# Homes for query, output and own tiles during the values, and products without a reader, in a two-block transformer kernel on eight cores

## The edit

Own tiles are asked for inside ffn1, when its tile 30 is done. The query has 14 homes of its own instead of 13, and 2 ring tiles instead of 3; the output has 3 homes and 5 ring tiles. Query loads are spread: 2 at the end of ffn1, 2 when in9 is done, 3 at in10, 2 at in11, 2 behind the third bias product (`gm_done` 3), 3 behind the maxima (`fmax_ok` 2). The output's loads are asked for at in12 instead of in8. VectorE copies `fqrow` before the low part of in10 and not after. TensorE gets 22 products of 256 columns at the beginning of the program, and 4 of 128 columns before each of the last four sums and before the folds; nothing reads them.

```diff
-AHEAD_FREE, AHEAD_X, AHEAD_LATE = 5, 2, 6
-AHEAD = AHEAD_FREE + AHEAD_X + AHEAD_LATE
+OWN_HOMES, SCORE_HOMES, HIDDEN_HOMES, X_HOMES, ROW_HOMES, KEY_HOMES = 5, 1, 1, 2, 2, 3
+AHEAD = OWN_HOMES + SCORE_HOMES + HIDDEN_HOMES + X_HOMES + ROW_HOMES + KEY_HOMES
+OWN_LOAD = 30
...
-OUT_RING = 6
+OUT_RING = 5
...
-        ahead = [arena[:, at:at + D] for at in (mix_at - 2 * D, mix_at - D, NKEY * SEQ - 6 * D, cand_at)]
+        ahead = [arena[:, at:at + D] for at in (mix_at - 2 * D, mix_at - D, cand_at, NKEY * SEQ - 6 * D, tops_at, scores_at)]
         ahead += [over("ahead_hT", [P, D], "hT_pad", 0, F32)[:, :]]
-        ahead += [x_flat[:, i * D:(i + 1) * D] for i in range(AHEAD_X)]
-        ahead += [arena[:, mix_at + i * D:mix_at + (i + 1) * D] for i in range(4)]
-        ahead += [early[:, 0, :], early[:, 1, :]]
+        ahead += [x_flat[:, i * D:(i + 1) * D] for i in range(X_HOMES)]
+        ahead += [arena[:, lin_at + i * D:lin_at + (i + 1) * D] for i in range(ROW_HOMES)]
+        ahead += [arena[:, i * D:(i + 1) * D] for i in range(KEY_HOMES)]
-        out_home = [xsn, xgain]
+        out_home = [x_own, xsn, xgain]
...
-                if n == mixed_at("in8"):
+                if n == mixed_at("in12"):
                     sp.wait_ge(sums_done, 6)
...
+            def hold_clock(n, bank, rows, cols):
+
+                for _ in range(n):
+                    nc.tensor.matmul(ps[:, bank, 0:cols.shape[1]], rows, cols, start=True, stop=True)
+
+            pe.wait_ge(set_ok, 1)
+            hold_clock(22, 3, scs[:, 0:P], scs[:, 0:SEQ])
...
             for i in range(PE_LAST):
                 n = 4 * PK - PE_LAST + i
+                hold_clock(4, 5, ident, ident)
                 pe.wait_ge(rows_in[n % GRING], 16 * (n // GRING + 1))
...
                 if i == PE_LAST - 2:
+                    hold_clock(4, 5, ident, ident)
                     pe.wait_ge(used, 4 * PK - PE_LAST)
...
+            nc.gpsimd.memset(scs[:, 0:SEQ], 0.0).then_inc(set_ok, 1)
...
+            pool.wait_ge(tile_done, plan["ffn1"][0] + OWN_LOAD)
+            for i in range(OWN_HOMES):
+                pool.dma_start(ahead[i], stream[plan["own_ahead"][0] + i]).then_inc(ahead_in, 16)
+            pool.wait_ge(ahead_in, 16 * OWN_HOMES)
             rows_wait(pool, "ffn1")
-            for i in range(AHEAD_FREE):
-                pool.dma_start(ahead[i], stream[plan["own_ahead"][0] + i]).then_inc(ahead_in, 16)
+            query_tiles(OWN_HOMES, SCORE_HOMES + HIDDEN_HOMES)
             pool.wait_ge(xn_ok, OWN_X)
             pool.wait_ge(small_done, GH + 3)
-            pool.wait_ge(ahead_in, 16 * AHEAD_FREE)
-            for i in range(AHEAD_FREE, AHEAD_FREE + AHEAD_X):
-                pool.dma_start(ahead[i], stream[n_tiles + i]).then_inc(ahead_in, 16)
+            pool.wait_ge(tile_done, mixed_at("in9") + 1)
+            query_tiles(OWN_HOMES + SCORE_HOMES + HIDDEN_HOMES, X_HOMES)
             pool.wait_ge(pq_done, FQ0_DONE)
-            for i in range(AHEAD_FREE):
-                pool.dma_start(ahead[i], stream[n_tiles + i]).then_inc(ahead_in, 16)
+            pool.wait_ge(tile_done, mixed_at("in10") + 1)
+            query_tiles(0, 3)
+            pool.wait_ge(tile_done, mixed_at("in11") + 1)
+            query_tiles(3, OWN_HOMES - 3)
             pool.wait_ge(og_ok, 1)
             nc.gpsimd.tensor_tensor(og, og, par("g_m"), ALU.mult).then_inc(og_g_ok, 1)
-            pool.wait_ge(tile_done, at("mix_in", 15) + 1)
-            for i in range(AHEAD_FREE + AHEAD_X, AHEAD):
-                pool.dma_start(ahead[i], stream[n_tiles + i]).then_inc(ahead_in, 16)
+            pool.wait_ge(gm_done, 3)
+            query_tiles(AHEAD - KEY_HOMES - ROW_HOMES, ROW_HOMES)
+            pool.wait_ge(fmax_ok, 2)
+            query_tiles(AHEAD - KEY_HOMES, KEY_HOMES)
...
-            split_lo(dve, "mix_in", 10)
             dve.wait_ge(tile_done, mixed_at("fq3") + 1)
             nc.vector.tensor_copy(fqrow, ps[:, 1, 0:P]).then_inc(qrow_ok, 1)
+            split_lo(dve, "mix_in", 10)
```

More of the change, by code:

```diff
@@ L324, in build @@
         causal = sb("causal", [P, 3, P], BF16)
-        (keysT, qhT, scs, scs2, tv, ti, cand, cand2, tops, topi, pa, pb, slot, kf, eq, ix, dots, gel, wexp, x_pT), peer_end = carve(
+        SPARE = 224
+        (keysT, qhT, scs, scs2, tv, ti, cand, cand2, tops, topi, pa, pb, slot, kf, eq, ix, dots, gel, wexp, _, x_pT), peer_end = carve(
             GRING * D, 2 * PH * NKEY, 2 * PH * OWN, 4 * NKEY, 4 * NKEY, 4 * PK, 4 * PK, 2 * PK * PK, 2 * PK * PK, 2 * PK, 2 * PK,
-            2 * PK, 2 * PK, 4 * PK, 4 * PK, 2 * PK * PK, 4 * PK, 2 * PK, 2 * PK, 2 * PK, KC * OWN)
+            2 * PK, 2 * PK, 4 * PK, 4 * PK, 2 * PK * PK, 4 * PK, 2 * PK, 2 * PK, 2 * PK, SPARE, KC * OWN)
         keysT = keysT.rearrange("p (i n) -> p i n", n=NKEY)
@@ L358, in build @@
         ahead_in = sem("ahead_in")
-        cand_at = GRING * D + 2 * PH * (NKEY + OWN) + 8 * NKEY + 8 * PK
-        assert 4 * PK * PK >= D
-        assert 13 * D <= mix_at - 2 * D and mix_end <= mix_at - 2 * D and peer_end <= NKEY * SEQ - 6 * D and 4 * D <= 2 * KC * L2
-        ahead = [arena[:, at:at + D] for at in (mix_at - 2 * D, mix_at - D, NKEY * SEQ - 6 * D, cand_at)]
+        scores_at = GRING * D + 2 * PH * NKEY
+        cand_at = scores_at + 2 * PH * OWN + 8 * NKEY + 8 * PK
+        tops_at = cand_at + 4 * PK * PK
+        lin_at = 4 * L2 + 2 * FALL + 3 * D
+        assert 2 * PH * OWN + 4 * NKEY >= D and 4 * PK * PK >= D and peer_end - KC * OWN - tops_at >= D
+        assert 4 * L2 + 2 * FALL >= KEY_HOMES * D and 9 * L2 >= ROW_HOMES * D
+        assert mix_end <= mix_at - 2 * D and peer_end <= NKEY * SEQ - 6 * D
+        x_flat = xT[:, :, :].rearrange("p a b -> p (a b)")
+        ahead = [arena[:, at:at + D] for at in (mix_at - 2 * D, mix_at - D, cand_at, NKEY * SEQ - 6 * D, tops_at, scores_at)]
         ahead += [over("ahead_hT", [P, D], "hT_pad", 0, F32)[:, :]]
-        x_flat = xT[:, :, :].rearrange("p a b -> p (a b)")
-        ahead += [x_flat[:, i * D:(i + 1) * D] for i in range(AHEAD_X)]
-        ahead += [arena[:, mix_at + i * D:mix_at + (i + 1) * D] for i in range(4)]
-        ahead += [early[:, 0, :], early[:, 1, :]]
+        ahead += [x_flat[:, i * D:(i + 1) * D] for i in range(X_HOMES)]
+        ahead += [arena[:, lin_at + i * D:lin_at + (i + 1) * D] for i in range(ROW_HOMES)]
+        ahead += [arena[:, i * D:(i + 1) * D] for i in range(KEY_HOMES)]
         assert len(ahead) == AHEAD
         own_home = dict(zip(OWN_ORDER, ahead))
-        out_home = [xsn, xgain]
+        out_home = [x_own, xsn, xgain]
         tile_done = sem("tile_done")
@@ L1171, in own_tile @@
                 if label in own_home:
-                    pe.wait_ge(ahead_in, 16 * AHEAD_FREE)
+                    pe.wait_ge(ahead_in, 16 * OWN_HOMES)
                     return v3(own_home[label], 512)
@@ L1352, in _ @@
                     between(k, t)
-            def hold_clock(n):
-                for _ in range(n):
-                    nc.tensor.matmul(ps[:, 3, 0:P], ident, ident, start=True, stop=True)
             swTv, pTv = v3(swT, P), pT.rearrange("p (g s n) -> p g s n", g=2, s=3)
@@ L1383, in _ @@
             last.then_inc(fpv_done, 1)
-            hold_clock(3)
+            hold_clock(3, 3, ident, ident)
             pe.wait_ge(y_ok, 1)
             nc.tensor.transpose(ps[:, 6, 0:P], yf, ident).then_inc(yt_done, 1)
-            hold_clock(4)
+            hold_clock(4, 3, ident, ident)
             pe.wait_ge(y_ok, 2)
@@ L1414, in _ @@
                 if c == 0:
-                    hold_clock(5)
+                    hold_clock(5, 3, ident, ident)
                     pe.wait_ge(res_ok, 1)
@@ L1431, in _ @@
                         else:
-                            pe.wait_ge(ahead_in, 16 * (AHEAD_FREE + AHEAD))
+                            pe.wait_ge(ahead_in, 16 * (OWN_HOMES + AHEAD))
                     w = ring[:, (first + i) % RING, :] if i < in_ring else ahead[i - in_ring]
@@ L1759, in _ @@
             rows_wait(act, "nsa_v_late")
-            act.wait_ge(set_ok, 1)
+            act.wait_ge(set_ok, 2)
             vzv = vz_hi[:, :, :].rearrange("p (t a q) n -> p t a q n", t=TT, q=2)
@@ L1959, in _, with query_tiles @@
                         last.then_inc(blk_ok, 1)
+            def query_tiles(first, count):
+                for i in range(first, first + count):
+                    pool.dma_start(ahead[i], stream[n_tiles + i]).then_inc(ahead_in, 16)
+            pool.wait_ge(tile_done, plan["ffn1"][0] + OWN_LOAD)
+            for i in range(OWN_HOMES):
+                pool.dma_start(ahead[i], stream[plan["own_ahead"][0] + i]).then_inc(ahead_in, 16)
+            pool.wait_ge(ahead_in, 16 * OWN_HOMES)
             rows_wait(pool, "ffn1")
-            for i in range(AHEAD_FREE):
-                pool.dma_start(ahead[i], stream[plan["own_ahead"][0] + i]).then_inc(ahead_in, 16)
+            query_tiles(OWN_HOMES, SCORE_HOMES + HIDDEN_HOMES)
             pool.wait_ge(xn_ok, OWN_X)
```

(18 more changed lines are left out.)

## The program it belongs to

```python
def second_block(x, ...):
    h_res = jnp.concatenate([meta, x], axis=1)
    hn = _rmsnorm(h_res, norm_mix[layer])
    z = hn @ w_in[layer]                       # "in", "q", "og", "fq" tiles
    mq, mk, mv, mo, mi, mf, fq, fk, fv, ff = jnp.split(z, splits, axis=-1)
    ...
    h_res = h_res + jnp.concatenate([y_m, y_f], axis=-1) @ w_out[layer]     # output tiles
    h_res = h_res[:, N_META:]
    return h_res + _peer(_rmsnorm(h_res, norm_ffn[layer]), ...)

def _peer(x, w_query, sub_keys, u_emb, v_emb):
    qh = (xb @ w_query).reshape(tb, PEER_HEADS, 2, PEER_HALF)               # query tiles
    scores = jnp.einsum('thpc,hpnc->thpn', qh, keys32)
    ...
    u = u_emb[ids]
    act = jax.nn.gelu(jnp.einsum('ted,td->te', u, xb), approximate=False)
    return jnp.einsum('te,ted->td', gate * act, v_emb[ids])                 # the last sums
```

## Baseline

| what | value |
|---|---|
| median of 3 runs | 950.64 us |
| the profiled execution, time and span | 951.41 us, 949.6 us |
| spans of the 8 cores | 939.0 to 949.6 us |
| mean granted TensorE clock of the cores | 0.921 to 0.930 |
| TensorE matmul busy | 792.5 us (83%) |
| VectorE, ScalarE busy | 677.9 us (71%), 477.0 us (50%) |
| DMA moved | 172.87 MB, mean 182 GB/s |
| DMA by slice of 23.7 us, from 689 us on | 237, 198, 281, 135, 218, 11, 282, 330, 310, 339, 159 GB/s |

### Its profile

How to read it: one execution, slowest core, us unless ns; L and a number is a source line. 1 busy time by engine, 2 the same in 40 slices (tenths; PEclk the granted TensorE clock), 3 DMA queues, 4 the chain that set the end, 5 groups by cost and what they waited for, 6 DMA issues and landing times.

```text
span 949.6 us, 16423 instructions; the slowest of 8 cores (939.0 to 949.6 us)
## 1 busy us (share of the span) xinstructions
PE 792.5 (83%) x6656; PEld 707.9 (75%) x6656; DVE 677.9 (71%) x1178; ACT 477.0 (50%) x818; POOL 110.9 (12%) x121
## 2 busy tenths in 40 slices
PE   4999999999999999999999999999999797600002
PEld 4877699999999998768889999999988455200000
DVE  3695468877888889954447988888766562496675
ACT  4565457655555667974747655556563432100000
POOL 0000000000000006200000000000011001077760
PEclk9999999999999999998999999999999798755555
DMA  8552255555555555243027555555576836099994
GB/s 286 172 191 96 68 177 171 185 182 194 182 189 188 183 177 153 90 154 113 1 93 233 182 191 184 186 191 181 192 237 198 281 135 218 11 282 330 310 339 159
DMA packets 48315, 172.87 MB, mean 182 GB/s; under 512 B 5520, under 2 KB 6928, under 8 KB 47984
## 3 DMA queue, kind: packets, MB, share of 16 engines
q1 hardware_dynamic: 35616, 126.19, 40.5%
q0 software_dynamic: 11808, 43.00, 13.9%
q10 hardware_dynamic: 816, 2.63, 1.0%
HBM read 170.62 MB, written 0.13 MB: 180 GB/s over the span
## 4 chain that ended last, share of the span: by engine, by line
PE 72%; DVE 8%; POOL 8%; DMA 6%; issue 4%; ACT 2%; POOLq 0%; DVEq 0%; SPq 0%; ACTq 0%
PE ps L592 10%; PE ps L594 10%; PE ps L593 10%; POOL arena L1983 7%; PE ps L622 6%; PE ps L620 6%; PE ps L621 6%; PE ps L1345 2%; DMA arena<-peer_v,ids 2%; PE ps L838 2%; DMA ring<-stream 2%; DMA early<-stream 2%; DVE ring_lo L577 2%; PE ps L639 1%; PE ps L1086 1%
## 5 line engine op out<-in xcount | busy, mean ns | idle before, releaser
L592 PE MATMUL ps<-ffn_x_hi,ffn_hi 128*128 128x256 f32 x672 | 188.7, 281 | 0.0
L594 PE MATMUL ps<-ffn_x_hi,ring_lo 128*128 128x256 f32 x672 | 188.4, 280 | 0.0
L593 PE MATMUL ps<-ffn_x_lo,ffn_hi 128*128 128x256 f32 x672 | 187.4, 279 | 0.0
L577 DVE TENSOR_TENSOR ring_lo<-ring,ffn_hi 128x1024 fp32r<-128x1024 f32 x132 | 160.2, 1218 | 3.3 <-ACT ffn_hi L570 3.1
L570 ACT ACTIVATE ffn_hi<-ring 128x1024 fp32r<-128x1024 f32 x132 | 138.8, 1055 | 35.9 <-PE ps L622 29.9
L592 PEld LDWEIGHTS ps<-ffn_x_hi,ffn_hi 128*128 128x128 f32 x672 | 126.1, 188 | 0.1
L593 PEld LDWEIGHTS ps<-ffn_x_lo,ffn_hi 128*128 128x128 f32 x672 | 126.2, 188 | 0.0
L594 PEld LDWEIGHTS ps<-ffn_x_hi,ring_lo 128*128 128x128 f32 x672 | 125.9, 187 | 0.0
L1477 PE MATMUL ps<-arena 128*32 128x256 f32 x32 | 3.8, 569 | 115.6 <-DMA arena<-peer_v,ids 115.5
L622 PE MATMUL ps<-hT_hi,ring_lo 128*128 128x256 f32 x352 | 99.0, 281 | 0.0
L621 PE MATMUL ps<-hT_lo,ffn_hi 128*128 128x256 f32 x352 | 98.7, 280 | 0.0
(11 more groups left out here) (597 smaller groups left out, 1984.0 us busy)
## 6 DMA issues: line engine op xcount, KB each, us to landing
ring<-stream SPq DMA_DIRECT2D x232, 512.0 KB, 4.0
arena<-stream POOLq DMA_DIRECT2D x12, 512.0 KB, 9.5
prm<-params SPq DMA_DIRECT2D x1, 1060.0 KB, 15.1
xT<-x_in ACTq DMA_DIRECT2D x2, 512.0 KB, 6.6
arena<-keys ACTq DMA_DIRECT2D x1, 1024.0 KB, 9.1
ahead_hT<-stream POOLq DMA_DIRECT2D x2, 512.0 KB, 16.1
xT<-stream POOLq DMA_DIRECT2D x2, 512.0 KB, 4.5
arena<-stream SPq DMA_DIRECT2D x2, 512.0 KB, 7.7
```

Source lines behind the costliest of these rows:

```text
L577: nc.vector.tensor_tensor(ring_lo[:, n % RING, :], ring[:, n % RING, :], W_HI[name][tile % HI].bitcast(F32), ALU.subtract).then_inc(lo_ok, 1)
L592: nc.tensor.matmul(ps[:, bank, 0:width], w_hi[:, c, :], x_hi[:, c, :], start=(c == 0), stop=False)
L593: nc.tensor.matmul(ps[:, bank, 0:width], w_hi[:, c, :], x_lo[:, c, :], start=False, stop=False)
L594: last = nc.tensor.matmul(ps[:, bank, 0:width], w_lo[:, c, :], x_hi[:, c, :], start=False, stop=(c == KC - 1))
```

## Forecast, written ahead of the run

Transfers, not arithmetic, were taken to bound TensorE from the mixer's end to the peer query. Gains 8.5 + 2 + 6.3 + 2 + 1 - 2 = 17.8 us, with 1 us given for small waits: 934 us, range 928 to 941.

## Timing with the edit

Faster: a run takes 1.1% less time than it did.

The changed kernel takes 941.0 us (median of 4 runs, 934.89 to 941.25) against 950.19 us before (median of 4, 949.13 to 950.72). The ratio is 0.9889, with a 95% interval of 0.9848 to 0.993: 9 us faster. The profiled execution took 941.25 us, its slowest core 939.4 us, the other cores 924.2 to 934.4 us. Medians take in a few executions in which one die ran 4 to 9% longer at a lower granted clock; ratios leave them out.

The account below looks back on a forecast made before the run.

Parts of the forecast that it names:

- The wait before the query: Before the peer query, TensorE's 8.5 us wait for the last early tile should go, with 2 us of half clock.
- The wait at the transpose of the own queries: At L1304, TensorE's 6.3 us wait behind a VectorE copy should go, with another 2 us of half clock.
- Small waits in the dense stretch: Behind the second value tile, some 21 tiles (11 MB) must land in about 39 us; 1 us given for small waits.
- Products at the beginning: At the program's start, dummies raise the clock: up to 2 us possible, 1 us counted as they may end early.
- Products at the end: At the program's end, twelve dummies stand behind the last rows and may add 2 us.
- The path to a slower kernel: Behind the second value tile, traffic getting only 185 GB/s starts the query 20 us late: about 955 us; slower 0.04.

## Review

### Why the prediction held with its largest terms and overstated the sum

The kernel became 9 us faster (950.19 to 941.0 us), and 934 us had been forecast, with 928 to 941 us as the range: the direction was right, and the time lies just at the range's edge. The interval of the measured ratio (935.7 to 943.5 us) reaches beyond it, so that the edge was not passed is partly luck. The main cause is that transfers were taken out of two places where TensorE stood waiting for them. Mean of the eight cores: the stretch from the last value product to the first query product went from 18.4 to 11.0 us and the one behind it, freed of half clock, from 20.4 to 18.3 us; the values went from 51.7 to 46.9 us. That is 14.3 us, of which products that nothing reads at the program's end took 4.1 us back. With 1.4 us from the program's beginning and 0.5 us in the gathers that makes the 12 us by which the mean span fell, where 16.8 us had been summed up.

- **The wait before the query, 8.5 us and 2 us of half clock (forecast 10.5, measured 9.5 on the mean core).** The size was right, the reason half right. It was put down to asking for the last tiles while the values run. With only that undone the query started 2.1 us later, and the time did not change (940.47 us). With six late loads instead of five, and three query tiles and six output tiles in the ring instead of two and five, the wait was back: 18.7 us to the query, 947.29 us, which is 0.9941 of the kernel before on the same chip against 0.9889 for the change. What counts is how many bytes are left to land when the last value product is done: 4.87 MB reached each core between it and the query before the change and at least as much with six late loads (18.4 and 18.7 us), 3.3 to 3.4 MB with five (13.1 us), 0.9 to 2.1 MB after the change (11.0 us, the stretch's own work). The moment of asking is one way to lower it and fewer tiles behind that point another, and this change does both.
- **The wait at the transpose of the own queries, 6.3 us and 2 us of half clock (forecast 8.3, measured 4.8 on the values as a whole).** Two reasons were named, the copy put ahead of the split and the five loads moved away. The first gained nothing: with the old order the values took 45.7 us, with the new one 46.9. It took the 0.9 to 2.4 us that were left at the transpose down to at most 0.6, and the next wait, told of below, came in exchange. The second did it: with these loads back in their old places and the old order, the wait was 6.4 to 7.4 us on seven cores and 3.7 on one, the values 53.2 us and the time 948.27 us (0.9935 of the kernel before on the same chip, against 0.9843 with the old order alone).
- **Small waits in the dense stretch (forecast 1 us, measured 3.5 us on the mean core).** This term was mis-sized. 21 tiles in 39 us had been seen to need 282 GB/s, which is near what the channel had shown, and the margin was read as room. But the loads come in bunches: three output tiles stand in SyncE's queue right ahead of a ring tile, and GpSimd's query tiles beside it. That ring tile took 12.6 us to land, and a wait of 3.1 us before the products of `forget_bias`, with a granted clock of 0.83 around it, followed on the slowest core, 2.2 to 3.0 us on four more. Behind this tile's split VectorE still had a reciprocal of 3.55 us, whose input had been ready nearly 8 us earlier; it stood idle for 3.61 us ahead of the split, so this place is part of the wait, and another was not tried. With the three output loads asked for four value tiles earlier in the order, from 720 to 740 us, where the changed kernel's channel moved only 148 GB/s, the wait was gone from all cores, the values took 43.4 us and the kernel 934.57 us. The 3.5 us are what the values lack to the 8.3 us of the point above. With the old order of copy and split the wait all but went too, to 1.2 and 0.2 us on two cores, and the values took 45.7 us; so the output loads alone do not make it.
- **Products at the beginning (forecast 1 us, measured 1.1 us).** The first gate product of the first layer starts at 21.0 us instead of 22.1 and the values 1.4 us earlier; in six further profiles with these products it starts at 20.8 to 21.7 us. These products, which nothing reads, run from 1.1 to 13.6 us and cost the first real product next to nothing: it starts at 13.23 us on the slowest core, where its input from VectorE is 0.7 us later as well, and at 13.4 us on the mean of the eight cores in both kernels. The products behind it then go at about twice the rate, 30 records in 12 to 16 us against 16. Of the up to 2 us that this could give, TensorE now idles 0.5 us away in 16 to 20 us. The start was not undone by itself.
- **Products at the end (forecast 2 us lost, measured 4.1 us).** Twelve of them were counted as lying behind the last rows, at a price from 16 records of the folds, 1.66 us or 0.10 us each. But a call is two records, each took 0.25 us at half clock and 0.14 us at full clock, and sixteen calls lie behind the first of the four rows: 6.1 us in the chain, of which a faster clock in the folds (1.00 us instead of 1.66) gives some back. The price could have been read before the change, where four such calls stood behind the query as eight records, 1.09 us. Without the products at the end the stretch of the last sums was 5.2 us instead of 9.4 and the kernel took 932.33 us. They could not pay: in the kernel before, only 5.3 us of work were there to be sped up, and the clock rose when that work was nearly over.
- **The path to a slower kernel (forecast: 20 us given back in the dense stretch, if its traffic got only 185 GB/s)** named the right stretch, and a sixth of its size was given back there, but not for its reason: the channel moved 305 and 301 GB/s. Single tiles came late behind others at a full rate.

The mean of the cores fell by 12.0 us and the time by 9.2 us, because the time is that of the slowest core and the new wait strikes some cores and not others; the changed kernel's cores lie 15 us apart in the profile (924.2 to 939.4 us) where they lay 11 us apart. One of its four runs, 934.89 us, had all cores between 927.6 and 933.1 us. The core of 939.4 us has half of its lag from elsewhere: from the first gather to the last sums it took 110.6 us, the mean 106.5, and it was the slowest there before too (111.8 and 107.0). With only the order of copy and split undone the kernel took 935.05 us at nearly the same mean span, and there the core that was longest in the gathers had no long values. Whether that is the order's doing or chance is open.

### What to carry to other kernels

When a stage starts late for a transfer, count the bytes that have to land between the last release and its first use, and take tiles out of that stretch; asking a little earlier for the same tiles is worth less. When loads are moved, look at the stretch that they are moved to with the order in the queue in mind: a prefetched ring tile behind three others is late although the mean rate would do. Products that keep the clock up belong where the engine waits for something whose time they cannot move; between sums that are themselves the end of the program they are the path.

### What the runs showed of the hardware

The matrix products with both operands in plain float32 that were counted here show as two records each: 22 calls gave 44, with 256 columns, and lasted 12.5 us. At 128 columns eight records took 2.01 us at half clock and 1.09 us at full clock. Records are not calls when a price per call is wanted.

The granted clock followed the work. With the products at the beginning, which run from 1.1 us on, the first entry of the upper level stands at 4.0 to 6.6 us, without them at 15.3 to 19.6 us (the first layer's products start at 12.4 to 14.6 us). The records of the products that nothing reads start 0.43 us apart before this entry and 0.22 us apart behind it. By the Trainium skill, "TensorE: Matmul & The Clock Gate", Part 1, the default state is throttled and activity releases the throttle; the trace agrees, with sixteen records of the first layer in 12 to 16 us before and thirty after.

A wait need not be long to cost the clock. With five late loads, cores that waited 2.0 and 1.6 us before the query ran its first 24 records in 4.40 and 4.48 us, the one that waited 4.4 us in 4.92 us, and five cores that waited 1.5 to 1.9 us in 2.78 us. The trace of the clock has half clock for 3.4 us on the first two, 6.8 us on the third and none around the query on the five. Waits of the same length can so differ by 1.7 us in what they cost. The new wait of the changed kernel shows the same: 3.0 and 3.1 us brought 6.8 us of half clock on three cores and 49.2 to 49.7 us of values, 2.8 us brought 3.4 us and 47.8 us, 2.2 us none and 46.4 us; the three cores with 0.6 us or no wait took 43.4 to 44.4 us.

Transfers that one engine asked for made those of another land later. Ring tiles that SyncE asked for in 720 to 740 us landed after a median of 6.1 to 10.1 us on the eight cores with query tiles of GpSimd's in that window, and after 3.8 to 5.5 us with the same order and those loads later. Of those asked for in 740 to 760 us it was 9.9 to 13.2 us with SyncE's own output tiles beside GpSimd's query tiles, and 5.3 to 8.5 us with the query tiles alone. The Trainium skill says in "DMA: Bandwidth & Descriptors", under "Issuing engines are not separate DMA queues", that DMAs from several engines run on the same 16 DMA engines and interleave; these medians agree.
